# Memory keys and values made in the state-space stage, and kept in DRAM until they are used

### What is the reference?

```python
def memory_cross_attention(h, mem_n, wq, wkv, wo):
    ...
    kv = (mem_n @ wkv).reshape(bsz, m, 2, XA_HEADS, XA_DH)
    ...
# in second_block
x = x + memory_cross_attention(rmsnorm_2(x, norm_xattn_w[l]), rmsnorm_2(mem, norm_mem_w[l]), ...)
```

### Which lines change?

The steps of the memory leave `side_order`. Transposes and norm stand around the modulation in front of the state-space stage, and two of the 16 products in front of the output's products of each of the first seven tiles, with one pair ahead of them in the first round. Memory, norm and results lie in ring slots 1 and 2 in that time, the weights pass through slots 3 and 0. The result is stored to DRAM at the end of the stage, SyncE's queue waits for the store before it loads the next blocks, and the keys and values are loaded into the arena for h = 0.

```diff
--- before.py
+++ after.py
@@ -143,6 +143,9 @@
             "y": (6, 7), "yb": (2,)}
 
 
+MEMORY = [("xk", n) for n in range(8)] + [("xv", n) for n in range(8)]
+
+
 def s5_order():
 
     for i in range(-2, S5_TILES + 1):
@@ -151,6 +154,8 @@
         if 0 <= i + 1 < S5_TILES:
             for step in ("fi0", "fb", "mm0", "fi1", "mm1"):
                 yield step, i + 1
+        if -1 <= i < S5_TILES - 1:
+            yield from MEMORY[2 * i + 2:2 * i + 4]
...
     if first:
-        yield from steps("memin", 0, 4) + steps("subk", 0, 4)
+        yield from steps("subk", 0, 4)
...
-    if first:
-        yield "memsq", 0
...
     if first:
-        yield from steps("vtok", 0, 2) + [("z", 2)] + steps("ktok", 0, 2) + [("z", 3), ("memsum", 0), ("pa", 0), ("pb", 0), ("pa", 1), ("pb", 1)]
+        yield from steps("vtok", 0, 2) + [("z", 2)] + steps("ktok", 0, 2) + [("z", 3), ("pa", 0), ("pb", 0), ("pa", 1), ("pb", 1)]
     else:
         yield from steps("z", 2, 4) + steps("vtok", 0, 2) + steps("ktok", 0, 2) + [("pa", 0), ("pb", 0), ("pa", 1), ("pb", 1)]
     yield "eye", 0
-    kv = iter((steps("xk", 0, 8) + steps("xv", 0, 8)) * first)
     for lv in range(6):
         yield "ia", lv
-        yield from [x for x in (next(kv, None),) if x]
         yield "ib", lv
-        yield from [x for x in (next(kv, None),) if x]
     yield from steps("uw", 0, 2)
     for n in range(4):
         yield "sa", n
-        yield from [x for x in (next(kv, None),) if x]
         yield "sc", n
         yield "so", n
...
+    *[(f"memin0_{n}", 1) for n in range(4)],
     ("ada1_3", 2),
-    *[(f"s5_{step}{i}", len(S5_BANKS[step]), S5_BANKS[step]) for step, i in s5_order()],
+    ("memsum0_0", 1),
+    *[(f"{step}0_{i}", 1, (6 + i % 2,)) if (step, i) in MEMORY else (f"s5_{step}{i}", len(S5_BANKS[step]), S5_BANKS[step])
+      for step, i in s5_order()],
...
-    ("ada1_4", 2, lambda j: ("ada1_4", 0)),
-    ("glu", 4, lambda j: ("glu", 8 * (j // 2) + 7)),
+    ("xkv", 4, lambda j: (f"xk0_{4 * j + 3}" if j < 2 else f"xv0_{4 * j - 5}", 0), (3, 0)),
+    ("ada1_4", 2, lambda j: ("ada1_4", 0), (1, 2)),
+    ("glu", 4, lambda j: ("glu", 8 * (j // 2) + 7), (3, 0, 1, 2)),
     ("ada1_5", 2, lambda j: ("ada1_5", 0)),
     ("mlp1", 16, lambda j: ("mlp1", 16 * (j // 4) + 4 * (j % 4) + 3)),
     ("mix0", 6, lambda j: (("xr0_3", "gate0_3", "qkv0_3", "qkv0_7", "qkv0_11", "z0_3")[j], 0), (1, 2, 0, 1, 2, 0)),
-    ("xkv", 4, lambda j: (f"xk0_{4 * j + 3}" if j < 2 else f"xv0_{4 * j - 5}", 0), (1, 0, 1, 0)),
...
-        mem_in = at(14336, 2 * D).rearrange("p (t d) -> p t d", t=2)
-        memT = at(10240, KD * MEM).rearrange("p (k n) -> p k n", k=KD)
-        mem_h = at(12288, KD * MEM).rearrange("p (k n) -> p k n", k=KD)
-        kv_made, kv_kept = at(14336, 4096), nc.dram_tensor("kv_kept", (P, 4096), F32).ap()
+        mem_in = ring[:, 1, 2 * D:4 * D].rearrange("p (t d) -> p t d", t=2)
+        memT, mem_h = (ring[:, 2, 2048 * n:2048 * n + 2048].rearrange("p (k n) -> p k n", k=KD) for n in range(2))
+        kv_made, kv_read, kv_kept = ring[:, 1], at(14336, 4096), nc.dram_tensor("kv_kept", (P, 4096), F32).ap()
...
+        xkT = [x[:, 0:2048].rearrange("p (k n) -> p k n", k=KD) for x in (kv_read, ring[:, 3], kv_made)]
+        xv_tok = [x[:, 2048:4096].rearrange("p (t d) -> p t d", t=2) for x in (kv_read, ring[:, 3], kv_made)]
...
-        rstd_mem = at(19456, MEM)
+        rstd_mem = ring[:, 1, 0:MEM]
...
+            filled(sp, last_use[block0["mlp0"] + 14])
+            for t in range(2):
+                sp.dma_start(mem_in[:, t, :], I["mem_2"][0, t * P:(t + 1) * P, :]).then_inc(S("mem_landed"), 16)
+            w_kv = I["xattn_wkv_2"][0].rearrange("(k p) n -> p k n", p=P)
             sp.wait_ge(S("s5_spilled"), 16 * S5_TILES)
             for i in range(S5_TILES):
                 if i >= 2:
@@ -1055,6 +1060,13 @@
                 if i >= 2:
                     filled(sp, ticket0[f"s5_y{i - 2}"] + 1)
                 sp.dma_start(tile_E[i % 2], s5_store[i, :, 2048:4096]).then_inc(S(f"s5_E{i % 2}"), 16)
+                for j in {1: (0, 1), 3: (2,), 5: (3,)}.get(i, ()):
+                    load_block(sp, block0["xkv"] + j, w_kv[:, :, 512 * j:512 * j + 512])
+            for n in range(8):
+                emptied(sp, ticket0[f"xk0_{n}"])
+                emptied(sp, ticket0[f"xv0_{n}"])
+            sp.dma_start(kv_kept, kv_made).then_inc(S("kv_moved"), 16)
+            sp.wait_ge(S("kv_moved"), 16)
             ada_load(sp, block0["ada1_4"], 1, 4)
...
-            tail_blocks("xkv", "xattn_wkv_2")
+            for n in range(4):
+                emptied(sp, ticket0[f"subk0_{n}"])
+            sp.dma_start(kv_read, kv_kept).then_inc(S("kv_moved"), 16)
             tail_blocks("w2_0", "w_out_2")
-            for n in range(8):
-                emptied(sp, ticket0[f"xk0_{n}"])
-                emptied(sp, ticket0[f"xv0_{n}"])
-            sp.dma_start(kv_kept, kv_made).then_inc(S("kv_moved"), 16)
...
             norm_roots(act, "l1a", TBS)
+            for n in range(4):
+                memory("memin", n)
+            memory("memsq", 0)
             ada_keep(act, ticket0["ada1_3"], ada1_rows[3])
             norm_shift(act, "l1a", TBS, hT, shift_of(1, 0))
+            memory("memsum", 0)
             act.wait_ge(S("l1a_ready"), 2 * KD)
             for step, i in s5_order():
+                if (step, i) in MEMORY:
+                    memory(step, i)
+                    continue
...
+            emptied(dve, ticket0["memsum0_0"])
+            dve_step(dve, dve.reciprocal(rstd_mem, rstd_mem))
+            for k in range(KD):
+                dve.scalar_tensor_tensor(mem_h[:, k, :], memT[:, k, :], col("norm_mem_w_2", k), rstd_mem, ALU.mult, ALU.mult)\
+                   .then_inc(S("mem_mul"), 1)
...
+            def memory(step, n):
+
+                t = ticket0.get(f"{step}0_{n}")
+                if step == "memin":
+                    pe.wait_ge(S("mem_landed"), 32)
+                    bank = claim(pe, t)
+                    for j in range(4):
+                        c = (4 * (n % 2) + j) * P
+                        last = pe.transpose(bank[:, j * P:(j + 1) * P], mem_in[:, n // 2, c:c + P], ident[:, :])
+                    fill(last, t)
+                elif step == "memsum":
+                    bank = claim(pe, t)
+                    for k in range(KD):
+                        pe.wait_ge(S("mem_sq"), k + 1)
+                        last = pe.matmul(bank[:, 0:MEM], ones[:, :], mem_h[:, k, :], start=(k == 0), stop=(k == KD - 1))
+                    fill(last, t)
+                elif step == "xk":
+                    pe.wait_ge(S("mem_mul"), KD)
+                    w = block(pe, block0["xkv"] + n // 4, KD)
+                    bank = claim(pe, t)
+                    for k in range(KD):
+                        last = pe.matmul(bank[:, 0:MEM], w[:, k, n % 4 * P:(n % 4 + 1) * P], mem_h[:, k, :], start=(k == 0), stop=(k == KD - 1))
+                    fill(last, t)
+                elif step == "xv":
+                    w = block(pe, block0["xkv"] + 2 + n // 4, KD)
+                    tt, c = n % 4 // 2, n % 2 * 256
+                    bank = claim(pe, t)
+                    for k in range(KD):
+                        last = pe.matmul(bank[:, 0:256], mem_h[:, k, tt * P:(tt + 1) * P], w[:, k, c:c + 256], start=(k == 0), stop=(k == KD - 1))
+                    fill(last, t)
+
             mlp_products(pe, 0, TBS)
             norm_sums(pe, "l1a", TBS, hT)
+            for n in range(4):
+                memory("memin", n)
             ada1_products(pe, 3)
+            memory("memsum", 0)
             for k in range(KD):
                 pe.wait_ge(S("l1a_ready"), 2 * k + 2)
             for step, i in s5_order():
+                if (step, i) in MEMORY:
+                    memory(step, i)
+                    continue
...
                         emptied(pe, ticket0[f"xq{h}_{2 * hd + c}"])
-                        emptied(pe, ticket0[f"xk0_{2 * hd + c}"])
-                    if h == 1:
-                        pe.wait_ge(S("kv_moved"), 32)
+                    pe.wait_ge(S("kv_moved"), 32 + 16 * h)
```

More of the change, by code:

```diff
@@ L187 @@
              "fsq": 4, "fsum": 34, "fscl": 4, "pq": 34}
-SIDE_BANKS = {"glu": 2, "lsum": 1, "up": 1, "dn": 1, "msum": 1, "memin": 1, "subk": 1, "ab": 1, "xr": 1, "gate": 1, "lg": 2, "memsum": 1, "qkv": 1, "z": 1, "gs": 1, "ktok": 1,
-              "vtok": 1, "pa": 3, "pb": 2, "ia": 2, "ib": 4, "xk": 1, "xv": 1, "uw": 2, "sa": 1, "sc": 1, "so": 1, "os": 1, "w2": 1,
+SIDE_BANKS = {"glu": 2, "lsum": 1, "up": 1, "dn": 1, "msum": 1, "subk": 1, "ab": 1, "xr": 1, "gate": 1, "lg": 2, "qkv": 1, "z": 1, "gs": 1, "ktok": 1,
+              "vtok": 1, "pa": 3, "pb": 2, "ia": 2, "ib": 4, "uw": 2, "sa": 1, "sc": 1, "so": 1, "os": 1, "w2": 1,
               "xsum": 1, "xq": 1, "xscore": 1, "xturn": 1, "xout": 1, "wo": 1, "fsum": 1, "pq": 1}
@@ L962, in build @@
```

(37 more changed lines are left out.)

### Where does the old version spend its time?

One profiled execution on the slowest core, in us unless ns is written; L12 is line 12 of the kernel. 1 busy time (PEld: TensorE's weight loads), 2 busy tenths in 40 slices (PEclk: granted clock), 3 DMA queues, 4 the chain that ended last, 5 costly groups with the idle time before them and its releaser, 6 DMA issues.

```text
span 4232.5 us, 48329 instructions
## 1 busy us (share of the span) xinstructions
PE 3574.4 (84%) x18133; PEld 2306.1 (54%) x18133; DVE 2036.2 (48%) x4724; ACT 1011.0 (24%) x2324; POOL 1275.3 (30%) x1494
## 2 busy tenths in 40 slices
PE   7788988999999967899988999999778987655555
PEld 4455544555555556788877886776445653211111
DVE  3566044452232288211432253556766566667764
ACT  3565023200000021200532222113522312112111
POOL 0000001064224000000000034444434567776775
PEclk9899999999999988999988999999888998888878
DMA  5335911443433213643312379999757999999998
GB/s 187 120 120 187 295 45 32 159 157 124 146 135 125 102 73 127 218 158 139 105 40 80 129 266 346 361 358 339 259 193 246 367 375 399 410 409 409 396 409 350
DMA packets 341825, 941.29 MB, mean 222 GB/s; under 512 B 25864, under 2 KB 105172, under 8 KB 329076
## 3 DMA queue, kind: packets, MB, share of 16 engines
q0 software_dynamic: 150832, 565.17, 35.3%
q1 hardware_dynamic: 190368, 372.77, 24.4%
q10 hardware_dynamic: 420, 0.62, 0.0%
HBM read 910.16 MB, written 103.81 MB: 240 GB/s over the span
## 4 chain that ended last, share of the span: by engine, by line
PE 64%; DVE 14%; DMA 7%; ACT 6%; issue 5%; POOL 4%; SPq 0%; DVEq 0%; ACTq 0%
PE bank L780 21%; PE bank L2779 8%; PE bank L3015 5%; PE bank L2755 5%; DMA ring<-in_peer_u,arena 3%; PE bank L2556 3%; DMA arena<-in_peer_v,arena 3%; POOL arena L1257 2%; DVE ring L2412 2%; POOL ring L1248 2%; PE bank L2608 2%; PE bank L2713 1%; PE bank L2738 1%; PE bank L2874 1%; PE bank L2471 1%
## 5 line engine op out<-in xcount | busy, mean ns | idle before, releaser
L1248 POOL DMA_INDIRECT ring<-in_peer_u,arena x512 | 516.3, 1008 | 1322.3 <-DVE arena L2349 789.9
L3015 PE MATMUL bank<-arena 64*64 64x512 f32 x4096 | 609.9, 721 | 316.3 <-issue 301.1
L1257 POOL DMA_INDIRECT arena<-in_peer_v,arena x512 | 509.6, 995 | 187.9 <-issue 145.0
L3015 PEld LDWEIGHTS bank<-arena 64*64 64x64 f32 x4096 | 165.2, 155 | 674.6 <-issue 673.3
L780 PE MATMUL bank<-hT,ring 128*128 128x256 f32 (+1 forms) x1536 | 446.2, 453 | 3.3 <-ACT hT L683 3.3
L780 PE MATMUL bank<-arena,ring 128*128 128x256 f32 (+1 forms) x1536 | 442.1, 450 | 0.0
L2412 DVE SCALAR_TENSOR_TENSOR ring<-ring,bank 128x1024 f32<-128x1024 f32 x256 | 308.9, 1220 | 220.0 <-DMA ring<-in_peer_u,arena 218.5
L780 PEld LDWEIGHTS bank<-hT,ring 128*128 128x128 f32 x1536 | 294.1, 192 | 154.1 <-issue 127.1
L2779 PE MATMUL bank<-hT,ring 128*128 128x256 f32 x1536 | 366.1, 398 | 14.0 <-DVE hT L2120 13.2
L780 PEld LDWEIGHTS bank<-arena,ring 128*128 128x128 f32 x1536 | 291.8, 190 | 148.9 <-issue 121.7
L2779 PEld LDWEIGHTS bank<-hT,ring 128*128 128x128 f32 x1536 | 303.7, 201 | 96.7 <-issue 50.8
(11 more groups left out here) (541 smaller groups left out, 5061.9 us busy)
## 6 DMA issues: line engine op xcount, KB each, us to landing
ring<-in_mlp_w SPq DMA_DIRECT2D x32, 2048.0 KB, 7.9
ring<-in_ada_w SPq DMA_DIRECT2D x24, 2048.0 KB, 11.6
ring<-late_weights SPq DMA_DIRECT2D x40, 1024.0 KB, 8.0
late_weights<-in_mlp_w SPq DMA_DIRECT2D x32, 1024.0 KB, 11.8
ring<-weights_kept SPq DMA_DIRECT2D x32, 1024.0 KB, 8.0
s_store<-arena POOLq DMA_DIRECT2D x8, 2816.0 KB, 9.7
ring<-in_w_in SPq DMA_DIRECT2D x10, 2048.0 KB, 8.1
arena<-s_store SPq DMA_DIRECT2D x16, 1024.0 KB, 6.6
```

Source lines behind the costliest of these rows:

```text
L1248: pool.indirect_dma_start(u_row[k % ERING], None, I["peer_u_2"][0], bass.IndirectOffsetOnAxis(idxs[:, k // EXPERTS, k % EXPERTS:k % EXPERT ...
L1257: pool.indirect_dma_start(v_row[v % ERING], None, I["peer_v_2"][0], bass.IndirectOffsetOnAxis(idxs[:, v // EXPERTS, v % EXPERTS:v % EXPERT ...
L3015: last = pe.matmul(banks[2 * r + n][QUADS[r if y == 0 else 1 - r], :], diag[QUADS[r], s, :], v_row[s][QUADS[r], 512 * n:512 * n + 512], st ...
```

### What were the times without the change?

| | before |
|---|---|
| median of 3 runs | 4234.95 us |
| the profiled execution | 4234.33 us, span 4232.5 us |
| TensorE busy | 3574.4 us (84%) |
| VectorE busy | 2036.2 us (48%) |
| ScalarE busy | 1011.0 us (24%) |
| GpSimd busy | 1275.3 us (30%) |
| chain that ended last | PE 64%, DVE 14%, DMA 7%, ACT 6%, issue 5%, POOL 4% |
| 1608 to 1634 us, one tile of the state-space stage | PE busy 19.82 us, DVE 22.14 us, granted clock 0.93 |
| 2181 to 2255 us, the six levels for h = 0 | PE busy 73.94 us of 74, clock 0.98 |
| 2255 to 2315 us, scan and norm behind them | PE busy 47.50 us of 60, clock 0.80 |
| the 16 products: keys, values | 29.2 us and 31.2 us busy |

### What happened to the run time?

The edit cost 0.71% of the run time.

The changed kernel took 4265.08 us, the median of 8 runs (4262.19 to 4267.26), against 4235.09 us for the kernel before (8 runs, 4231.04 to 4236.14). The ratio is 1.0071, 95% interval 1.006 to 1.0082: slower by 30 us, where 20 us faster was forecast. The profiled execution has a span of 4259.2 us (4261.0 us by its own time) against 4232.5 us.

What follows compares the result with a forecast made beforehand. TensorE's chain with its hand-overs was taken as the bound. From 4235 us, 38 us saved in the mixer and 18 us added (14 in tiles, about 4 before) gave 4215 us, 8 times in 10 between 4198 and 4232 us.

Steps and rivals of the forecast that it cites:

- The step that failed: State-space stage: two products, about 7.2 us a tile, fill TensorE's 5.38 us idle before the output's products; 2 us on seven tiles.
- The wait for a bank: State-space stage: some 0.5 us a tile until ScalarE has emptied the bank that the output's products need.
- The memory's norm in front of the stage: In front of the state-space stage: this norm and the first pair of products together add about 4 us.
- The mixer's gain: Mixer's first half: work moved out saves 38 us, from levels, scan, and the memory's sum and transposes.
- The stretch in front of the levels: Mixer's first half: removing the memory's sum and transposes saves 3 us.
- The levels: Mixer's first half: six inversion levels fall from 12.27 us to about 8 us, some 4.2 us each, 25 us.
- The scan and norm behind them: Mixer's scan: removing four products, less about 1.3 us each for VectorE's hand-over (an estimate), saves 10 us.
- The end of the stage: State-space stage: the store of keys and values and the loads behind it should fit into the last two tiles.
- the forecast's small correction: State-space stage tiles: a little taken off the added time for a clock that falls less; no separate size given.
- The rival named in the forecast: Waited store delays loads and the clock takes part of the gain: about 4245 us; chance of slower 0.08.
- The store's part: Behind the stage: the waited store holds back the next modulation and gate loads, TensorE stands some 20 us.
- The clock's part: Mixer's emptier levels: a granted clock that falls takes 10 us of the gain.

### Why was the prediction wrong?

The forecast was 4215 us, 20 us faster; the change made the kernel 30 us slower, 4265.08 us against 4235.09 us.

The main cause of the slowdown: the pair of memory products was put behind the wait of TensorE in each tile of the state-space stage, not in it. `mm0` and `mm1` are the last products of a tile's first and second direction. TensorE idles 5.38 us in front of `mm1`, because `mm1` writes to the banks that `mm0` filled (4 and 5), and VectorE empties those only after its scan: in one tile it is through with them at 1609.45 us, and `mm1` starts at 1609.59 us. The change inserts the pair after `mm1`. So the 5.38 us stay, the pair's 7.2 to 7.8 us come on top, and the stage takes 317.1 us in place of 252.4 us, 65 us more (58 us for the eight pairs, 7 us behind the last tile), against 39 us won in the mixer. Moving the pair in front of `mm1`, with nothing else touched, took the kernel to 4192.92 us, 72 us less than the changed kernel (67 us less than a second measurement of it) and 1% faster than the kernel before (ratio 0.9904, 0.9887 to 0.9921), and the stage to 251.1 us.

Point by point:

- **The step that failed** was that TensorE sits idle 5.38 us "in front of the output's products", so that a pair put there, 7.2 us, would cost only some 2 us a tile. It cost 7.9 us. The row read was one of the products with a 64x128 operand, which belong to `mm1`; the output's products are the two shapes behind it in the timeline, with no idle time before them. Read rightly, the same row says that the pair fills no wait: two products of 3.65 us on eight tiles are 58 us and not 18 us, and the forecast would have been about 4255 us, slower.
- **The wait for a bank was right.** A memory product fills one of the two banks that the output's products need, and they wait until ScalarE has emptied it: 0.56 us, forecast as 0.5 us. The changed kernel's trace puts this wait down to VectorE, but ScalarE's copy ends 0.14 us before the output's products start (1621.53 and 1621.67 us), and with the second product alone left in this place VectorE is still in its scan, and the wait is 0.56 us again.
- **The memory's norm in front of the stage costs nothing**, where some of 4 us had been allowed. VectorE's reciprocal (1.75 us) and eight products (3.26 us) ran while TensorE transposed for the first tile; the first `mm1` comes 42.47 us after the norm's sum begins, 42.65 us before.
- **The mixer's gain was right in sum, 38.8 us against 38 us, and not in its terms.** The stretch in front of the levels gave 14.2 us (163.1 to 148.9 us) where 3 us were forecast. The memory's norm stood there on the chain: its sum took 3.45 us, and TensorE then stood still for 6.51 us until ScalarE and VectorE had done the norm; the steps behind it took 25.3 us then and 21.2 us now. The levels gave 22.0 us (75.5 to 53.5 us) where 25 us were forecast: a level takes 7.8 us at a granted clock of 1.00, close to the forecast's 8 us, but 9.3 us at 0.82. The scan and norm behind them gave 2.6 us (58.5 to 55.9 us) where 10 us were forecast. Without the memory's products the scan's first step takes 6.4 us, at a clock of 0.91; the other three take 9.7 us each, at 0.50, while with these products in them the four took 8.7 to 11.4 us, at 0.75 to 1.00. Had all four taken 6.4 us, some 10 us more would have been won (an estimate from these steps), so the clock took what the scan should have gained.
- **The end of the stage** costs 6.8 us more, where the store and the loads had been expected to fit. Issuing one of the loads ahead of the wait for the store took 1.7 us off the stage, so the wait in the queue is the smaller part; the 10 MB of the store, the modulation's two blocks and the gate's first two all start behind the last product. From the modulation's loads to the gate's first product the DMA share is 0.99 (25.5 us at 362 GB/s), which speaks for the bytes; it was not tested alone.
- **The clock worked the other way from the forecast's small correction.** The forecast took off a little because a fuller stage would let the clock fall less, but the idle time stayed, and it costs more than itself. With it `mm1` takes 3.78 us and without it 2.06 us, the same 32 matmuls. Therefore a pair in the wait costs the tile nothing: with the pair in front of `mm1` a tile takes 25.7 us, before the change, without any memory products in the stage, 26.3 us. With seven eighths of these products left out it takes 26.8 us, and the kernel 4194.6 us, no less than with all of them.
- **The rival named in the forecast**, a store that holds back the loads for 20 us and a clock that takes 10 us from the mixer's gain, would have given 4245 us and stays 20 us short of the measured time. The store's part was too large: the whole end of the stage cost 6.8 us. The clock's part was about right: levels and scan together gave 10.4 us less than forecast, but that was made up in front of the levels. The main cost, 58 us for the eight pairs, is in neither part.

### What carries over to other kernels?

An idle time belongs to the instruction that ends it. Before work is put "into the wait", find in the program which step that instruction is, and check that the new work stands in front of it in the engine's order; a few microseconds behind it, the same work is paid in full. On TensorE, count the slow matmuls behind a wait as part of the wait: filling it returned the wait and the clock, which here made 7 us of products free. And check a sum term by term even when the total comes out right.

### What did the runs show of the hardware that had not been expected?

The granted clock makes the place of 7 us of work decide over more than 7 us. After idle times of 5.38 and 4.32 us the 32 matmuls of `mm1` took 3.4 to 3.8 us, after 1.74 us, or none, 2.06 us; the clock granted over a tile was 0.88 to 0.90 in the first cases and 1.00 in the others, so part of the tile ran at 1.2 GHz and the rest at 2.4 GHz. The slow part followed the idle time, also when the order of instructions was the same and only the work in front of `mm1` was made shorter.

The length of the wait does not decide alone. After the change three of the scan's four steps ran at a granted clock of 0.50, 9.7 us each, with no wait of TensorE longer than about 0.8 us in them, while TensorE was busy 8.9 us of each with short products. The memory's products, when they stood there, kept the clock at 0.75 to 1.00. The traces of two variants, the one with the pair in front of `mm1` and the one with a load issued ahead of the wait for the store, show the same: eight matmuls that take 1.16 us in the first step take 2.07 us in the other three. Which of its properties made the emptier scan slow was not tested.

The Trainium skill, TensorE: Matmul & The Clock Gate, "Part 1: The HAM clock gate", says that TensorE's array stands at half rate unless activity releases the throttle, and falls back to it after idleness. By that rule, the traces of the tiles agree: in them the level falls only behind the long wait, and comes back within `mm1` or the products behind it. The scan just told fits it less well, since the level stayed low there through waits of under 1 us.

A kernel with seven eighths of 16 products left out was as slow as the one with all of them, 4194.6 us against 4192.92 us, with TensorE busy 21.64 us of 26.77 us in a tile against 24.93 us of 25.74 us.

The same kernel measured 4265.08 us in one series of runs and 4259.59 us in another, 0.13% apart, with traces whose stage is equal to 0.1 us. A difference of less than 0.2% between kernels of different series is therefore not read here.
